# Which column groups the four 32-column quarters of TensorE sum for adaLN, and in which phase of the kernel

## The edit

A group is now four of the old column groups, (layer, a) with a = 0, 1, 2: quarter q of the array sums old group 4a + q over all eight row blocks, so a group needs eight chunks, in two halves of four (`mod_half`), one copy, and one to three joins (`PARTS`): either up to four old groups of columns at once, or one gate row. The join picks the quarter with columns of the identity in place of the ones. Layer 0's third group (old 8 to 11) is now summed in the first mixer's last two steps, and its two gate rows are joined in the FFN; all three groups of layer 1 lie in the gate and up phase. The down phase has none.

```diff
-        MODS = [(0, cg) for cg in range(12)] + [(1, cg) for cg in range(12)]
-        def stream_mod(l, cg):
-            for half in range(2):
-                stream.append((cols(w_ada[l], 4 * half, 4, 512 * cg, 512), (4, 512),
-                               (mod_psum, MODS.index((l, cg)) + 1)))
-            at_mod[l, cg] = len(stream) - 2
+        GROUPS = [(l, a) for l in range(DEPTH) for a in range(3)]
+        PARTS = []
+        for m, (l, a) in enumerate(GROUPS):
+            PARTS += ([(m, "cols", 0, 4)], [(m, "row", 0, 1), (m, "row", 1, 1), (m, "cols", 2, 2)],
+                      [(m, "cols", 0, 2), (m, "row", 2, 1), (m, "row", 3, 1)])[a]
+        def stream_half(m, half):
+            l, a = GROUPS[m]
+            at_mod[m, half] = len(stream)
+            for q in range(4):
+                stream.append((cols(w_ada[l], 4 * half, 4, 512 * (4 * a + q), 512), (4, 512),
+                               (mod_psum, 2 * m + half + 1)))
...
-        GU_MODS = (0, 1, 2, 3, 5, 6, 7, 8)
-        DOWN_MODS = (0, 1, 3, 4, 6, 7)
+        GU_HALVES = {0: (3, 0), 1: (3, 1), 2: (4, 0), 3: (4, 1), 5: (5, 0), 6: (5, 1)}
+        GU_PARTS = {0: 5, 1: 6, 2: 7, 4: 8, 5: 9, 6: 10, 7: 11, 8: 12, 9: 13}
...
             for i in range(5):
...
-                    for cg in ((), (4, 5), (6,), (7,), (8, 9))[i]:
-                        stream_mod(0, cg)
+                    for m, half in ((), ((1, 0),), ((1, 1),), (), ((2, 0), (2, 1)))[i]:
+                        stream_half(m, half)
...
-            def mod_quarters(l, cg):
-                m = MODS.index((l, cg))
-                if m >= 4:
-                    pe.wait_ge(mod_taken, m if m <= 10 else m - 1)
-                for half in range(2):
-                    w = chunk(pe, at_mod[l, cg] + half)
-                    for k in range(4):
-                        ins = M(ps[32 * k:32 * k + 32, mod_bank(m), :], c_pad[:, 4 * half + k, :], w[:, k, :],
-                                start=(half == 0), stop=(half == 1))
+            def mod_half(m, half):
+                if half == 0 and m:
+                    pe.wait_ge(mod_taken, (0, 1, 4, 5, 5, 5)[m])
+                w = [chunk(pe, at_mod[m, half] + q) for q in range(4)]
+                for k in range(4):
+                    for q in range(4):
+                        ins = M(ps[32 * q:32 * q + 32, group_bank(m), :], c_pad[:, 4 * half + k, :], w[q][:, k, :],
+                                start=(half == 0 and k == 0), stop=(half == 1 and k == 3))
                 ins.then_inc(mod_psum, 1)
-            def mod_join(l, cg):
+            def mod_join(p):
+                m, kind, q, nq = PARTS[p]
                 pe.wait_ge(mod_copied, m + 1)
+                if p:
+                    pe.wait_ge(mod_taken, p if p < 5 else p - 1)
...
-                    ins = M(ps[:, mod_bank(m), :], ones, part, start=True, stop=True)
+                    ins = M(ps[:, part_bank(p), :], ident[:, 32 * q:32 * q + 1].to_broadcast([P, P]), part,
+                            start=True, stop=True)
...
+                    picks = ident.rearrange("p (q n) -> p q n", n=32)[:, q:q + nq, 0]
                     for i in range(4):
-                        ins = M(ps[:, mod_bank(m), i:i + 1], part[:, P * i:P * i + P], ones[:, 0:1],
+                        ins = M(ps[:, part_bank(p), nq * i:nq * i + nq], part[:, P * i:P * i + P], picks,
                                 start=True, stop=True)
...
                 for j in range(8):
                     if j + 2 < 8:
                         drive(j + 2)
-                    if l == 0 and j < 6:
-                        mod_quarters(0, 4 + j)
+                    if l == 0 and j in (0, 1, 6):
+                        mod_half(*{0: (1, 0), 1: (1, 1), 6: (2, 0)}[j])
                     project(4 + j)
-                    if l == 0 and j < 6:
-                        mod_join(0, 4 + j)
+                    if l == 0 and j in (2, 3, 4):
+                        mod_join(j - 1)
+                    if l == 0 and j == 7:
+                        mod_half(2, 1)
...
-                        if g - 1 in GU_MODS:
-                            mod_join(*FFN_MODS[GU_MODS.index(g - 1)])
-                        if g in GU_MODS:
-                            mod_quarters(*FFN_MODS[GU_MODS.index(g)])
+                        if g in GU_PARTS:
+                            mod_join(GU_PARTS[g])
+                        if g in GU_HALVES:
+                            mod_half(*GU_HALVES[g])
```

More of the change, by code:

```diff
@@ L194, in build, with group_bank, part_bank @@
         Y_BANK = (6, 1)
[L196 to L200, removed]
+        def group_bank(m):
+            return 1 if m == 4 else 0
+        def part_bank(p):
+            return 0 if p < 5 else 6 + p % 2
         def const(name):
@@ L285, in in_chunk @@
             return c // 2, P * (c % 2)
-        FFN_MODS = MODS[10:]
         GG = FT // 2
-        GU_MODS = (0, 1, 2, 3, 5, 6, 7, 8)
-        DOWN_MODS = (0, 1, 3, 4, 6, 7)
+        GU_HALVES = {0: (3, 0), 1: (3, 1), 2: (4, 0), 3: (4, 1), 5: (5, 0), 6: (5, 1)}
+        GU_PARTS = {0: 5, 1: 6, 2: 7, 4: 8, 5: 9, 6: 10, 7: 11, 8: 12, 9: 13}
         at_mod, at_in, at_glu, at_out, at_gu, at_down = {}, {}, {}, {}, {}, {}
@@ L293, in build @@
             if l == 0:
-                for cg in range(4):
-                    stream_mod(0, cg)
+                stream_half(0, 0)
+                stream_half(0, 1)
             for i in range(5):
@@ L313, in build @@
                         stream.append((cols(w[0], 0, KC, 256 * g, 256), (KC, 256), (e_low, 4 * g + 2 * i + 2)))
-                    if g in GU_MODS:
-                        stream_mod(*FFN_MODS[GU_MODS.index(g)])
+                    if g in GU_HALVES:
+                        stream_half(*GU_HALVES[g])
                 for n in range(GG):
@@ L318, in build @@
                     stream.append((cols(w_down[0], 2 * n, 2, 0, D), (2, D), (e_low, 4 * GG + 2 * n + 2)))
-                    if n in DOWN_MODS:
-                        stream_mod(*FFN_MODS[len(GU_MODS) + DOWN_MODS.index(n)])
         U0 = 6 * GG
@@ L330, in chunk @@
             return slot(n, stream[n][1])
-        assert PER_JOB % SLOTS == 0 and UPJ % SPLITS == 0 and 4 * GG % SPLITS == 0 and len(FFN_MODS) == len(GU_MODS) + len(DOWN_MODS)
+        assert PER_JOB % SLOTS == 0 and UPJ % SPLITS == 0 and 4 * GG % SPLITS == 0
         turns = PER_JOB // SLOTS
@@ L540, in modulate, with mod_copy @@
                       bias=mod_s[:, which, kc:kc + 1], scale=mod_a[:, which, kc:kc + 1]).then_inc(hT_act, 1)
-            def mod_copy(l, cg):
-                m = MODS.index((l, cg))
-                act.wait_ge(mod_psum, m + 1)
+            def mod_copy(m):
+                act.wait_ge(mod_psum, 2 * m + 2)
                 if m >= 3:
-                    act.wait_ge(mod_joined, m - 2)
-                nc.scalar.copy(mod_part[:, m % 3, :], ps[:, mod_bank(m), :]).then_inc(mod_copied, 1)
+                    act.wait_ge(mod_joined, max(p for p in range(len(PARTS)) if PARTS[p][0] == m - 3) + 1)
+                nc.scalar.copy(mod_part[:, m % 3, :], ps[:, group_bank(m), :]).then_inc(mod_copied, 1)
             act.dma_start(prms[:], prm).then_inc(params_in, 16)
@@ L561, in _ @@
             norm(0)
-            for cg in range(4):
-                mod_copy(0, cg)
+            mod_copy(0)
             for l in range(DEPTH):
@@ L586, in _ @@
                         gelu(n // 2 - 4)
-                    if l == 0 and 3 <= n <= 8:
-                        mod_copy(0, 1 + n)
+                    if l == 0 and n in (5, 11):
+                        mod_copy(1 if n == 5 else 2)
                 gelu(2)
@@ L636, in _ @@
                             silu(g - 1)
-                        if g - 1 in GU_MODS:
-                            mod_copy(*FFN_MODS[GU_MODS.index(g - 1)])
+                        if g - 1 in GU_HALVES and GU_HALVES[g - 1][1] == 1:
+                            mod_copy(GU_HALVES[g - 1][0])
                     def high_down(n):
@@ L655, in _ @@
                         nc.scalar.copy(a_hi[:, n % 2], a_T[:, 2 * n:2 * n + 2, :]).then_inc(a_high, 1)
-                        if n - 1 in DOWN_MODS:
-                            mod_copy(*FFN_MODS[len(GU_MODS) + DOWN_MODS.index(n - 1)])
             act.wait_ge(diff, 1)
@@ L742, in norm, with take @@
                     norm_tile(n, t)
[L744 to L749, removed]
+            def take(p):
+                m, kind, q, nq = PARTS[p]
+                l, a = GROUPS[m]
+                cg = 4 * a + q
+                dve.wait_ge(mod_joined, p + 1)
+                bank = ps[:, part_bank(p), :]
+                if kind == "row":
                     dve.wait_ge(gbias_in, 32 if l == 0 else 64)
@@ L753, in take @@
                 else:
-                    if m:
-                        dve.wait_ge(mod_taken, m)
-                    ins = V.tensor_copy(mod_raw[:, 4 * cg:4 * cg + 4], bank[:, 0:4])
+                    if p:
+                        dve.wait_ge(mod_taken, p)
```

(64 more changed lines are left out.)

## The computation

```python
c_act = silu(c)                                  # 1 x 1024
for l in range(2):
    mod = c_act @ w_ada[l] + b_ada[l]            # w_ada[l]: 1024 x 6144, f32, 25 MB
    sh_m, sc_m, g_m, sh_f, sc_f, g_f = split(mod, 6)
    h = rms_norm(x) * (1 + sc_m) + sh_m
    proj = h @ w_in[l]                           # 1024 x 1280
    y = concat(rms_norm(s5_mixer(proj)), rms_norm(attention(proj))) @ w_out[l]
    x = x + g_m * y
    h = rms_norm(x) * (1 + sc_f) + sh_f
    f = dense_swiglu(h) if l == 0 else moe_swiglu(h)   # dense 2816 wide; 8 experts, top 2
    x = x + g_f * f
return rms_norm(x)
```

## The kernel as it stood

| | |
|---|---|
| time, median of 3 runs | 1673.96 us (1672.46 to 1674.6) |
| the profiled execution: time, span | 1676.31 us, 1674.5 us |
| TensorE busy | 1552.2 us (93%) |
| VectorE busy | 1373.8 us (82%) |
| ScalarE busy | 937.2 us (56%) |
| GpSimd busy | 257.4 us (15%) |
| chain that ended last, share by engine | PE 79%, DVE 15%, issue 3%, ACT 2%, POOL 1% |
| w_ada chunks loaded | 48 of 1024 KB |

### Its profile

The page is one execution under the profiler, slowest core; times in us unless marked ns, Lnnn a source line. Parts: engine busy times, 40 slices in busy tenths (PEclk is TensorE's granted clock), DMA queues, the critical chain, the costliest instruction groups (busy, mean ns, idle before and its releaser), DMA issues.

```text
span 1674.5 us, 22079 instructions
## 1 busy us (share of the span) xinstructions
PE 1552.2 (93%) x7674; PEld 1240.0 (74%) x7674; DVE 1373.8 (82%) x1503; ACT 937.2 (56%) x1065; POOL 257.4 (15%) x186
## 2 busy tenths in 40 slices
PE   4797979999987788999999999999999999999996
PEld 0676569887666656887887887887887887887885
DVE  7998557544479747998998998998998998998997
ACT  2011243333310214876876886886886886886884
POOL 5476079002147300000000000000000000000000
PEclk9898989999988887999999999999999999999999
DMA  9373369786811134999998998998998998998991
GB/s 361 116 249 130 98 226 301 253 288 248 305 51 51 51 113 150 361 369 317 370 367 310 369 370 307 370 368 310 367 370 309 367 369 310 367 371 309 368 370 56
DMA packets 217686, 465.17 MB, mean 278 GB/s; under 512 B 7328, under 2 KB 40224, under 8 KB 217632
## 3 DMA queue, kind: packets, MB, share of 16 engines
q1 hardware_dynamic: 216336, 460.39, 77.3%
q0 software_dynamic: 1008, 3.67, 0.6%
q10 hardware_dynamic: 288, 0.42, 0.1%
HBM read 463.40 MB, written 1.05 MB: 277 GB/s over the span
## 4 chain that ended last, share of the span: by engine, by line
PE 79%; DVE 15%; issue 3%; ACT 2%; POOL 1%; DMA 0%; DVEq 0%; ACTq 0%; POOLq 0%
PE ps L1454 12%; PE ps L1456 12%; PE ps L1455 12%; PE ps L1469 5%; PE ps L1471 5%; PE ps L1470 5%; PE ps L1294 3%; DVE xn L875 2%; PE ps L1361 2%; PE ps L1365 2%; PE ps L1363 2%; PE ps L1420 2%; PE ps L1164 2%; PE ps L1430 2%; PE ps L1220 2%
## 5 line engine op out<-in xcount | busy, mean ns | idle before, releaser
L1098 DVE TENSOR_TENSOR w_lo<-ring,w_hi 128x1024 fp32r<-128x1024 f32 x672 | 807.9, 1223 | 84.8 <-ACT w_hi L685 51.5
L685 ACT CAST w_hi<-ring 128x1024 fp32r<-128x1024 f32 x672 | 706.6, 1055 | 233.6 <-PE ps L1456 136.8
L1454 PE MATMUL ps<-w_hi,hg_hi 128*128 128x512 f32 x896 | 357.6, 399 | 3.2 <-DVE hg_lo L1077 2.1
L1456 PE MATMUL ps<-w_lo,hg_hi 128*128 128x512 f32 x896 | 350.0, 391 | 0.0
L1455 PE MATMUL ps<-w_hi,hg_lo 128*128 128x512 f32 x896 | 349.6, 390 | 0.0
L1454 PEld LDWEIGHTS ps<-w_hi,hg_hi 128*128 128x128 f32 x896 | 168.6, 188 | 39.0 <-issue 4.0
L1456 PEld LDWEIGHTS ps<-w_lo,hg_hi 128*128 128x128 f32 x896 | 168.6, 188 | 36.0
L1455 PEld LDWEIGHTS ps<-w_hi,hg_lo 128*128 128x128 f32 x896 | 168.9, 188 | 35.5 <-issue 1.9
L1469 PE MATMUL ps<-w_hi,eT_hi 128*128 128x512 f32 x448 | 178.4, 398 | 5.4 <-DVE w_lo L1098 5.3
L1471 PE MATMUL ps<-w_lo,eT_hi 128*128 128x512 f32 x448 | 174.7, 390 | 0.0
L1470 PE MATMUL ps<-w_hi,eT_lo 128*128 128x512 f32 x448 | 174.6, 390 | 0.0
(11 more groups left out here) (256 smaller groups left out, 1943.4 us busy)
## 6 DMA issues: line engine op xcount, KB each, us to landing
ring<-moe_gate_dram SPq DMA_DIRECT2D x112, 1024.0 KB, 5.2
ring<-moe_up_dram SPq DMA_DIRECT2D x112, 1024.0 KB, 5.3
ring<-moe_down_dram SPq DMA_DIRECT2D x112, 1024.0 KB, 5.0
ring<-w_ada_dram SPq DMA_DIRECT2D x48, 1024.0 KB, 8.1
ring<-w_gate_dram SPq DMA_DIRECT2D x11, 1024.0 KB, 8.4
ring<-w_up_dram SPq DMA_DIRECT2D x11, 1024.0 KB, 5.6
ring<-w_down_dram SPq DMA_DIRECT2D x11, 1024.0 KB, 9.8
ring<-w_in_dram SPq DMA_DIRECT2D x10, 1024.0 KB, 9.8
```

The costliest lines, as they stand in the source:

```text
L685: nc.scalar.copy(w_hi[(U0 + u) % SPLITS][:], ring[:, n % SLOTS, UNIT * (u % 2):UNIT * (u % 2) + UNIT]).then_inc(e_high, 1)
L1098: TTo(w_lo[(U0 + u) % SPLITS][:], ring[:, n % SLOTS, UNIT * (u % 2):UNIT * (u % 2) + UNIT], w_hi[(U0 + u) % SPLITS][:].bitcast(F32), ALU.s ...
L1454: M(bank, hg_hi[:, kk, :], hi[:, part], start=(kk == 0), stop=False)
L1456: ins = M(bank, hg_hi[:, kk, :], lo[:, part], start=False, stop=(kk == KC - 1))
```

## A guess before measuring

Before the experts one chain sets the end, limited by TensorE in the FFN and VectorE in the first mixer. -16.0 - 2 + 7.4 + 0.9 + 1.5 + 2.5 - 1.5 = -7.2 us gives 1667 us, range 1660 to 1674.

## Measured

Run time stayed within half a per cent, up by 0.37%.

The changed kernel takes 1681.09 us (median of 6 runs, 1680.2 to 1682.71) against 1675.07 us for the kernel before (6 runs beside it): ratio 1.0037, 95% interval 1.0025 to 1.0049. It is slower by about 6 us. Lengths of stretches are read from one trace of each kernel; a stretch that an edit leaves alone differs by up to 1.2 us between such traces.

A forecast was written before the change was run, and what follows sets the result against it.

The forecast's parts named there:

- Waits in the gate and up phase: Gate and up phase: six steps load six 1.05 MB chunks, 16.7 us against about 16.2 of TensorE work; +1.5 us.
- Down phase: FFN down phase: six groups leave, 16.0 us off; loads fall from 23 to 11 chunks, which may free 2 us more.
- Cost of the quarter matmuls: TensorE: quarters already run four at a time, so summing another group per quarter leaves the matmuls' cost alone.
- TensorE's added work in the gate and up phase: Gate and up phase: 12 groups for 8, +7.4 us; nine joins (7.5 us) for eight (6.6), +0.9.
- First mixer: First mixer: fewer joins bring little; two more groups and halves needing four chunks delay projections and last read-out, +2.5 us.
- Start: Start of the kernel: three takes go, about 1.5 us off.
- strongest way to the slow side: Six steps and mixer: four chunks freed together empty the seven-slot ring; some 17 us of waits, about 1680 us; slower 0.09.

## Looking back

### Why the prediction was wrong

It expected 1667 us (1660 to 1674), 7 us faster; the kernel took 1681.09 us, 6 us slower. The main cause: FFN weights reach TensorE late in the gate and up phase, because the four slots that a half of an adaLN group (16 quarter matmuls on four chunks) needs are all given back at its end and the next gate chunk is loaded behind that. With the same bytes taken and given back chunk by chunk, the kernel took 1672.44 us.

**Waits in the gate and up phase: the step that failed.** The prediction added 1.5 us of waits, from a mean: 16.7 us of loads against 16.2 us of TensorE work per step. The phase went from 156.2 to 176.1 us, +19.9, of which about 7.9 are TensorE's added adaLN work, so 12 us came beyond the work. TensorE's waits for the low parts of split weights went from 0.4 to 10.7 us; about 1.1 us more went where TensorE, after one of these waits, ran matmuls at half speed (0.21 us a piece on the chain against 0.12, 297.4 to 300 us; granted clock 0.92 in the window 280 to 300 us, 1.00 in the kernel before). Two things were not in the mean:

- *When slots come free.* All four chunks of a half are needed before it starts and are given back when it ends, and SyncE issues loads in order. So each half is followed by a burst of loads with the next gate chunk behind it: given back at 261.5 us, landed at 277.1. ScalarE waited 68.2 us for gate chunks. With the same bytes, cut so that TensorE takes and gives back one chunk after every four matmuls, the phase fell from 176.1 to 167.8 us and the kernel to 1672.44 us (ratio to the kernel before 0.9986, interval 0.9977 to 0.9996); with that same cut but four chunks held to the half's end, it was 174.9 us and 1680.61 us (ratio 1.0031). So without this the change is not slower. With the chunks held but only a quarter of layer 1's adaLN bytes loaded the phase took 167.3 us: the rate of the loads is not a limit by itself, and neither is the holding; the loss is the burst, whole chunks queued by one late release.
- *What late weights meet.* From 260 to 300 us, GpSimd's table work stretches one split on VectorE from 1.2 to 4.1 us. In the kernel before, splits ran ahead of TensorE (19.6 of 20 us busy from 280 to 300 us although VectorE was busy 19.7); now they start late and TensorE stands. With the last three table doublings left out and the weights just as late (63.4 us of waits), the phase fell to 167.3 us. Early weights alone bring back 8.3 us, fast splits alone 8.8, out of 12: most of the loss needs both. The Trainium skill, "SBUF — State Buffer", section "SBUF: two separate sides", says that VectorE instructions with two SBUF inputs and GpSimd instructions that read SBUF share a port pair that one of them holds for its whole instruction. This case's trace agrees: 1.22 us a split without the table work, 4.13 beside GpSimd instructions of 4.5 to 5.5 us.

**Down phase: right in number, and part of it by luck.** Six groups leave it, for 16.0 us, and that step held. The prediction took 2 us more off because the phase loads 11 chunks in place of 23; -18.0 us was predicted, -19.3 measured (80.6 to 61.3 us). But TensorE waited for no weights there in the kernel before either (only 3.0 us for the activations, in both), so fewer loads had nothing to free. What came off beside the groups is time of the FFN matmuls, 107.9 to 104.4 us. About 1.4 us of it lies at the start of the phase, where matmuls took 0.43 us a piece in place of 0.23 until 382.9 us in the kernel before (6.3 us in) and until 406.0 us in the changed one (3.3 us in). About as much more is the first matmul behind each group or last join, which took 0.43 or 0.35 us in place of 0.23.

**Cost of the quarter matmuls, right.** Letting each quarter of the array sum another column group leaves their time as it was: 16 take 3.62 us, eight took 1.85. TensorE's added work in the gate and up phase is about 7.9 us (six halves of 3.62 for eight groups of 1.85, and nine joins, about 1 us more than the eight) against 8.3 predicted.

**First mixer, undersized: +2.5 predicted, +6.4 measured (149.1 to 155.5 us).** The last half stood ahead of the last read-out, and its last chunks need slots that the last projection and the half before it give back; TensorE stood 8.35 us for them (7.78 us of load on the chain), and the read-out began at 168.1 in place of 160.1 us. Its matmuls then took 1.94 us in place of 3.80, right behind the half in place of behind a wait of 5.78 us, which gave 1.9 us back. With the half moved behind the read-out alone, the mixer took 152.2 us, 2 to 3 us less, and the kernel 1678.61 us. The remaining 3 us stay with the half, copy and join in series.

**Start: -1.5 predicted, -0.2 measured.** Three takes less moved the first `hT` from 59.7 to 59.6 us only. The takes cost about 0.2 us each. In both kernels two VectorE instructions behind them stand beside two multiplications on GpSimd of 3.60 us each and end with the second, at 59.5 us (3.08 and 3.54 us before, 3.60 and 3.55 after), so what the takes gave was lost in the first of the two.

The prediction did name the late release as its strongest way to the slow side, with 1680 us, but gave slower 0.09, and had nothing of the slow splits that it meets. The terms together: 10.1 (gate and up), 3.9 (mixer) and 1.3 (start) too low, 1.3 (down) and 0.8 (behind it) too high: -7.2 + 13.2 = +6.0 us.

What stays open: how the remaining 3 to 4 us of waits in the gate and up phase divide, since no run had both early weights and fast splits; whether taking each chunk as it lands or giving it back at once does more, since the run that did one did both; and that spreading the six halves over the phase, which brought it to 171.3 us and the kernel to 1674.12 us, still left 37.8 us of waits for gate chunks, more than expected.

### What to carry to other kernels

When one instruction sequence takes several chunks of a shared ring at once, work out the moment at which each slot comes free and what then stands ahead of the next urgent load; a mean of loads against work per step (16.7 against 16.2 us here) hides a wait of 15 us for one chunk. Cut chunks so that each is used up and given back by consecutive instructions: here that was worth 7 to 8 us with the same bytes and the same matmuls. And look at whether a stage is full of work only because its producer runs ahead: such a stage has no slack to give once its inputs are late.

### What the runs showed that was not expected

The late release and the slow splits are not additive: taking away either brings back 8.3 or 8.8 us of the same 12. The cut of a 1 MB load matters a little: with 8 KB in one piece per row in place of four of 2 KB, the first 20 us moved 365 and 366 GB/s in the two kernels cut so, against 342. In later windows the faster loads came with the early release and not with the cut: from 20 to 40 us 398 GB/s with each chunk given back at once, 371 with the same cut and the slots held, 378 in the changed kernel. With the slots held only about half a microsecond of the kernel's 1681 came of the cut, which is within the spread of the runs. And an adaLN group in the down phase cost TensorE a little more than its own matmuls: the first FFN matmul behind it took 0.43 us in place of 0.23.
